# Sample tokens repeated four times over 128 partitions in the state-space branch of a hybrid decoder step

## What was changed

The 32 sample tokens are laid out four times over 128 rows (two sequences by four copies by four tokens make a strip of 32 rows). The sample parts of transposes, scores, decays and scores by values then have 128 rows, with the mask TRI keeping one copy. Marks, made once at the start from constants by four small products, tell which copies carry high and low parts, and which sequence of a strip is meant; GpSimd copies the repeated columns. A new state is a product with 32 rows, and four, on four strips and four banks, are issued one after another: after unit 19, and after unit 0 of the next group.

```diff
@@ -42,8 +42,9 @@
-NEW_STATES = {19: ((0, "T1", 5), (1, "A0", 8)), 20: ((2, "A1", 7), (3, "T0", 6))}
-LATE_STATES = {0: ((4, "A0", 9), (5, "A1", 8)), 1: ((6, "T0", 7), (7, "T1", 7))}
+REP = 4
+NEW_STATES = {19: ((0, "T1", 5), (2, "A0", 8)), 20: ((4, "A1", 7), (6, "T0", 6))}
+LATE_STATES = {0: ((1, "A0", 9), (3, "A1", 8)), 1: ((5, "T0", 7), (7, "T1", 7))}
@@ -143,7 +144,8 @@
         B3 = sb("b3", P, F32R)
-        BM3 = sb("b3_masked", NB * P, F32R)[:, :].rearrange("p (b n) -> p b n", b=NB)
+        BM3 = sb("b3_masked", 2 * P, F32R)[:, :].rearrange("p (j n) -> p j n", j=2)
+        XR = sb("xc_repeated", 5 * P)[:, :].rearrange("p (t n) -> p t n", n=P)
         X3 = sb("x3", GW, F32R)
@@ -351,6 +357,14 @@
             return ap.rearrange("p (b t) -> p b t", t=w)
+
+        def repeat(ap):
+
+            return smp(ap).unsqueeze(2).to_broadcast([ap.shape[0], NB, REP, NS])
+
+        def repeated(ap):
+
+            return ap.rearrange("p (b q t) -> p b q t", q=REP, t=NS)
@@ -510,7 +524,8 @@
             for bk in SIDE:
-                pe.sem_inc(bk.free, 1)
+                if bk is not A1:
+                    pe.sem_inc(bk.free, 1)
             wait(const_first, 16)
@@ -540,6 +555,11 @@
                 wait(const_in, 16)
+                if L == 0:
+                    wait(marks_laid, 1)
+                    for n in range(3):
+                        mm(A1.t[:, n:n + 1], XR[0:1, n, :], ONES[0:1, 0:1], start=True, stop=True)
+                    mm(A1.t[:, NSM:2 * NSM], XR[0:NSM, 4, :], TRI[0:NSM, NPR:T], start=True, stop=True).then_inc(marks_spread, 1)
                 for k, bk in ((2, YB), (3, YO)):
@@ -561,19 +581,20 @@
                     wait_alone(pe, "pe", T0.free, T0.in_pre(L, 1))
+                    wait(steps_repeated, L + 1)
                     for v, a in enumerate((DT0, AC0, W0)):
                         for c in range(3):
-                            n = P if c < 2 else NSM
-                            last = tr(T0.t[0:n, c * 96 + v * 32:c * 96 + v * 32 + 32], a[0:32, c * P:c * P + n], ID[0:32, 0:32])
+                            rows = a[0:32, c * P:c * P + P] if c < 2 else STEP_R[0:32, v, :]
+                            last = tr(T0.t[:, c * 96 + v * 32:c * 96 + v * 32 + 32], rows, ID[0:32, 0:32])
                     last.then_inc(T0.full, 1)
-                def new_state(g, b, bk, n):
-                    wait(bk.free, bk.in_grp(L, g, n))
-                    mm(bk.t[:, :], BM3[0:3 * NSM, b, :], X3[0:3 * NSM, :], start=True, stop=True).then_inc(bk.full, 1)
-
-                def late_states(g, step):
-                    for b, bk, n in LATE_STATES[step]:
-                        new_state(g, b, BANKS[bk], n)
+                def four_states(g, steps):
+                    four = [s for step in steps for s in steps[step]]
+                    for b, name, n in four:
+                        wait(BANKS[name].free, BANKS[name].in_grp(L, g, n))
+                    for b, name, n in four:
+                        r = 32 * (b // 2)
+                        mm(BANKS[name].t[:, :], BM3[r:r + 32, b % 2, :], X3[r:r + 32, :], start=True, stop=True).then_inc(BANKS[name].full, 1)
@@ -620,8 +641,8 @@
                                 m = MH[h % 6]
-                                last = mm(YB.t[64 * r:64 * r + 64, c * P:c * P + w], XDT[0:w, c, h * HD:(h + 1) * HD],
-                                          m[0:w, c * P:c * P + w], start=True, stop=True)
+                                last = mm(YB.t[64 * r:64 * r + 64, c * P:c * P + w], XDT[:, c, h * HD:(h + 1) * HD],
+                                          m[:, c * P:c * P + w], start=True, stop=True)
                         last.then_inc(YB.full, 1)
@@ -641,8 +662,8 @@
                         project(gunit(L, g, k), k % 2, fill(L, k % 2, 1 + (g * GRP_U + k) // 2))
-                        if k < 2 and g > 0:
-                            late_states(g - 1, k)
+                        if k == 0 and g > 0:
+                            four_states(g - 1, LATE_STATES)
                         if g == 0 and k == 0:
@@ -695,24 +716,25 @@
                             use(YO, 0)
+                            wait(xr_ready, it(L, g, 5, 0))
                             for c in range(3):
-                                w = P if c < 2 else NSM
-                                last = tr(YB.t[0:w, c * P:c * P + P], XC[:, 0, c * P:c * P + w], ID)
+                                last = tr(YB.t[:, c * P:c * P + P], XC[:, 0, c * P:c * P + P] if c < 2 else XR[:, 0, :], ID)
                             last.then_inc(YB.full, 1)
...
                                 w = P if c < 2 else NSM
-                                last = mm(YO.t[0:w, c * P:c * P + w], XC[:, 0, c * P:c * P + w], XC[:, 1, c * P:c * P + w],
-                                          start=True, stop=True)
+                                last = mm(YO.t[:, c * P:c * P + w], XC[:, 0, c * P:c * P + P] if c < 2 else XR[:, 0, :],
+                                          XC[:, 1, c * P:c * P + w], start=True, stop=True)
                             last.then_inc(YO.full, 1)
...
                                 bk, n = ((T0, 3), (T1, 3), (T0, 4))[c]
-                                w = P if c < 2 else NSM
                                 use(bk, n)
+                                if c == 2:
+                                    wait(xr_ready, it(L, g, 5, 4))
                                 for i in range(4):
-                                    last = tr(bk.t[0:w, i * P:i * P + P], XC[:, 2 + i, c * P:c * P + w], ID)
+                                    last = tr(bk.t[:, i * P:i * P + P], XC[:, 2 + i, c * P:c * P + P] if c < 2 else XR[:, 1 + i, :], ID)
                                 last.then_inc(bk.full, 1)
@@ -736,12 +758,10 @@
                             mm(T0.t[:, :], BT[:, 1, :], XW[:, 1, :], start=True, stop=True).then_inc(T0.full, 1)
-                        if k in NEW_STATES:
-                            if k == 19:
-                                wait(bm_ready, it(L, g))
-                                wait(x3_ready, it(L, g))
-                            for b, bk, n in NEW_STATES[k]:
-                                new_state(g, b, BANKS[bk], n)
+                        if k == 19:
+                            wait(bm_ready, it(L, g))
+                            wait(x3_ready, it(L, g))
+                            four_states(g, NEW_STATES)
                         if k == 21:
@@ -927,8 +946,7 @@
                     act.wait_ge(T0.full, T0.in_pre(L, 1))
-                    fn(TOK[:, 0:192], T0.t[:, 0:192], ACT.Copy)
-                    fn(TOK[0:NSM, 192:288], T0.t[0:NSM, 192:288], ACT.Copy).then_inc(tok_ready, 1)
+                    fn(TOK[:, :], T0.t[:, 0:288], ACT.Copy).then_inc(tok_ready, 1)
                     act.drain().then_inc(T0.free, 1)
@@ -961,12 +979,11 @@
                             fn(m[:, c * P:(c + 1) * P], bk.t[:, c * P:(c + 1) * P], ACT.Relu, scale=-1.0, bias=TGV[:, c, 1, h:h + 1])
-                        fn(m[0:NSM, NPR:T], bk.t[0:NSM, NPR:T], ACT.Relu, scale=-1.0, bias=TGV[0:NSM, 2, 1, h:h + 1])
+                        fn(m[:, NPR:T], bk.t[:, NPR:T], ACT.Relu, scale=-1.0, bias=TGV[:, 2, 1, h:h + 1])
                         fn(EA[i % 3][r:r + 64, :], bk.t[r:r + 64, P:T], ACT.Exp)
...
                         act.drain()
-                        fn(m[:, 0:NPR], m[:, 0:NPR], ACT.Exp, scale=-1.0)
-                        fn(m[0:NSM, NPR:T], m[0:NSM, NPR:T], ACT.Exp, scale=-1.0).then_inc(decay_ready, 1)
+                        fn(m, m, ACT.Exp, scale=-1.0).then_inc(decay_ready, 1)
@@ -1070,11 +1087,10 @@
                             act.wait_ge(att_done, it(L, g))
+                            act.wait_ge(marks_kept, 1)
                             act.wait_ge(YB.full, YB.in_grp(L, g, 0))
                             fn(BT[:, 0:2, :], YB.t[:, 0:2 * P].rearrange("p (c n) -> p c n", c=2), ACT.Copy)
-                            for q in range(2):
-                                last = fn(B3[q * NSM:(q + 1) * NSM, :], YB.t[0:NSM, 2 * P:3 * P], ACT.Copy)
-                            last.then_inc(bt_ready, 1)
+                            fn(B3[:, :], YB.t[:, 2 * P:3 * P], ACT.Copy, scale=CST[:, C_SEQ + 2:C_SEQ + 3]).then_inc(bt_ready, 1)
                         if k == 15:
@@ -1093,9 +1109,7 @@
                             act.wait_ge(xt_ready, it(L, g, 3, 2))
-                            for q in (0, 2):
-                                last = fn(X3[q * NSM:(q + 1) * NSM, :], XW[0:NSM, 2, :], ACT.Copy)
-                            last.then_inc(x3_hi, 1)
+                            fn(X3[:, :], XW[:, 2, :], ACT.Copy, scale=CST[:, C_SEQ:C_SEQ + 1]).then_inc(x3_hi, 1)
                         if k == 14:
@@ -1349,6 +1363,14 @@
                     nc.vector.tensor_copy(SEL4[96:P, :], CST[96:P, C_ID + 96:C_ID + P])
+                    dve.wait_ge(marks_spread, 1)
+                    marks = CST[:, C_SEQ:C_SEQ + 6].rearrange("p (n s) -> p n s", s=2)
```

(54 more changed lines are left out.)

## What the kernel has to compute

```python
cb = einsum('bclgn,bcsgn->bclsg', cc, bc)          # scores of C with B
m = cb[..., None] * decay * dtc[:, :, None]
y_diag = einsum('bclsgr,bcsgrp->bclgrp', m, xc)    # scores by values
st = einsum('bcsgn,bcsgr,bcsgrp->bcgrpn', bc, w_state, xc)   # new state
s_fin = exp(a_cum[:, :, -1]) * s0 + st             # one state per sequence
```

## Baseline

| what | value |
| --- | --- |
| median of 3 runs | 2083.15 us (2082.86 to 2083.20) |
| span of the profiled execution | 2078.8 us |
| TensorE products, busy | 2032.7 us, 98% of the span |
| TensorE weight loads, busy | 1968.9 us, 95% |
| VectorE, busy | 1387.3 us, 67% |
| ScalarE, busy | 1083.2 us, 52% |
| GpSimd, busy | 69.6 us, 3% |
| mean granted TensorE clock | 0.997 of full |
| chain that ended last, by engine | TensorE 90%, VectorE 6% |

### Profiler output for the unedited kernel

The page is one execution under the profiler, slowest core; times in us unless marked ns, Lnnn a source line. Parts: engine busy times, 40 slices in busy tenths (PEclk is TensorE's granted clock), DMA queues, the critical chain, the costliest instruction groups (busy, mean ns, idle before and its releaser), DMA issues.

```text
span 2078.8 us, 39278 instructions
## 1 busy us (share of the span) xinstructions
PE 2032.7 (98%) x15582; PEld 1968.9 (95%) x15582; DVE 1387.3 (67%) x2339; ACT 1083.2 (52%) x2151; POOL 69.6 (3%) x156
## 2 busy tenths in 40 slices
PE   6999999999999999999989999999999999999999
PEld 6999999999999999999989999999999999999999
DVE  7566866866776864447575668668678668544574
ACT  6556456456555643355465555564564566333543
POOL 1001000000000000000000100000000000000000
PEclk9999999999999999999999999999999999999999
DMA  5555654564564465556635536536545544655564
GB/s 187 178 189 176 207 184 135 191 199 142 163 218 149 138 215 186 178 173 200 195 125 167 185 126 212 188 131 211 184 134 191 197 144 137 226 178 179 168 203 136
DMA packets 117831, 365.30 MB, mean 176 GB/s; under 512 B 28320, under 2 KB 32240, under 8 KB 116496
## 3 DMA queue, kind: packets, MB, share of 16 engines
q1 hardware_dynamic: 110560, 335.43, 49.3%
q10 hardware_dynamic: 6048, 24.41, 3.1%
q0 software_dynamic: 1040, 2.95, 0.4%
HBM read 334.50 MB, written 32.01 MB: 176 GB/s over the span
## 4 chain that ended last, share of the span: by engine, by line
PE 90%; DVE 6%; ACT 1%; DVEq 1%; DMA 1%; issue 1%; ACTq 0%; SPq 0%
PE main L492 27%; PE main L494 26%; PE main L493 26%; DVE wlo L1245 1%; PE yb L623 1%; DVE conv_sum L1499 1%; DVE h_lo L1245 1%; PE yo L638 1%; PE yo L627 1%; PE t L715 1%; DVEq L1671 1%; DVE y_or_x L1673 1%; PE a L613 0%; DVE mix L1670 0%; PE a L691 0%
## 5 line engine op out<-in xcount | busy, mean ns | idle before, releaser
L492 PE MATMUL main<-h_hi,whi 128*128 128x288 f32 x3888 | 1163.9, 299 | 19.9 <-DVE h_lo L1245 13.4
L493 PE MATMUL main<-h_lo,whi 128*128 128x288 f32 x3888 | 1148.9, 295 | 0.0
L494 PE MATMUL main<-h_hi,wlo 128*128 128x288 f32 x3888 | 1145.4, 295 | 0.0
L1245 DVE TENSOR_TENSOR wlo<-raw,whi 128x1024 fp32r<-128x1024 f32 x568 | 691.3, 1222 | 344.7 <-ACT whi L838 331.0
L492 PEld LDWEIGHTS main<-h_hi,whi 128*128 128x128 f32 x3888 | 730.7, 188 | 35.5 <-issue 25.6
L838 ACT ACTIVATE whi<-raw 128x1024 fp32r<-128x1024 f32 x568 | 579.0, 1054 | 314.4 <-DMA raw<-wts 169.8
L493 PEld LDWEIGHTS main<-h_lo,whi 128*128 128x128 f32 x3888 | 732.1, 188 | 3.5 <-issue 1.9
L494 PEld LDWEIGHTS main<-h_hi,wlo 128*128 128x128 f32 x3888 | 733.6, 189 | 0.0
L1499 DVE SCALAR_TENSOR_TENSOR conv_sum<-conv_in,gpar_sb,conv_sum 128x312 f32<-128x312 f32 x144 | 90.2, 626 | 113.6 <-ACT conv_sum L1016 105.5
L492 PE MATMUL main<-yssd_hi,whi 128*128 128x288 f32 x512 | 151.8, 296 | 2.7 <-DVE yssd_lo L1245 2.7
L494 PE MATMUL main<-yssd_hi,wlo 128*128 128x288 f32 x512 | 151.6, 296 | 0.0
(11 more groups left out here) (282 smaller groups left out, 1845.8 us busy)
## 6 DMA issues: line engine op xcount, KB each, us to landing
raw<-wts SPq DMA_DIRECT2D x568, 512.0 KB, 3.6
work<-s_t SPq DMA_DIRECT2D x32, 512.0 KB, 5.4
ssm_s<-work ACTq DMA_DIRECT2D x8, 2048.0 KB, 8.4
y_or_x<-xs SPq DMA_DIRECT2D x16, 288.0 KB, 4.3
xs<-y_or_x ACTq DMA_DIRECT2D x6, 576.0 KB, 5.6
y_or_x<-x SPq DMA_DIRECT2D x4, 576.0 KB, 5.7
xs<-y_or_x POOLq DMA_DIRECT2D x4, 576.0 KB, 5.8
work<-kc_t SPq DMA_DIRECT2D x8, 256.0 KB, 3.9
```

The source lines that it names most:

```text
L492: mm(out, w_hi, x_hi_, start=start, stop=False)
L493: mm(out, w_hi, x_lo_, start=False, stop=False)
L494: return mm(out, w_lo, x_hi_, start=False, stop=stop)
L1245: return tt(dst, raw, hi.bitcast(F32), ALU.subtract)
```

## Expected

TensorE, busy for 98% of the span, was taken to bound the kernel. 2083.2 - 6 (state waves) - 5.4 (value products) + 1.5 (marks, copies, banks) = 2073.3 us, stated as 2073.5 us, range 2065 to 2081.

## Timing with the edit

Run time went up by 1.4%.

The changed kernel takes 2111.15 us (median of 4 runs, 2109.27 to 2112.89), the kernel before 2083.01 us in the same comparison: ratio 1.0135, 95% interval 1.0122 to 1.0147. It is 28 us slower.

The account below looks back on a forecast made before the run.

Parts of the forecast that it names:

- I allow 1.5 us: Cost added for the marks at the start, GpSimd's repeated copies before each layer's first turn, and four banks wanted at once.
- 0.73 us for a wave of four: New sample states: 0.48 us if row strips overlap plus 0.25 us entering and leaving, instead of 1.10 us; 6 us less.
- a step of their own: Value products with 32 rows lose the 0.17 us before their first weight load, in each of 32 pairs: 5.4 us less.
- The 11.4 us forecast: The savings: 6 us from state products in 16 waves and 5.4 us from the value products.
- a term that the prediction put at nothing: Transposes go by one each 0.11 us with either size; time taken from other engines should not come off the end.
- no wait was recorded where the change acts: TensorE's products there stand between projection products without recorded wait, so what leaves its queue should come off the end.
- The rival: Products in row strips don't overlap; waits of some 1 us come twice in each of 8 groups: 2089 us; slower: 0.07.

## Looking back

### Why the prediction was wrong

The forecast was 2073.5 us, with 2065 to 2081 us as the range; the measured time is 2111.15 us.

**The main cause.** The changed kernel issues all four late state products of a group at once, after unit 0 of the next group, and so needs four PSUM banks together. One of them, T1, still holds the sum of squares that the group norm reads; before, its product stood one unit later. TensorE waits for it six times, 23.5 us, and after five of the six runs at the 1.2 GHz level for some microseconds, which brings the six boundaries of groups from 124.1 to 156.9 us. With that one product moved back by a unit and all else kept, the changed kernel took 2079.57 us instead of 2111.15 us; with that one product moved forward in the kernel before and nothing else changed, 2107.52 us against 2082.26 us.

**The step that failed** is "I allow 1.5 us" for the marks, the repeated copies and "four banks wanted at once after the first unit of the next group". Those cost some 39 us (32.8 us where one group follows another, six times, and 6.0 us at the start); the one bank by itself gave back 31.6 us of them when its product was moved. The bank was named but not looked up. The kernel before had the answer, in VectorE's and ScalarE's timeline at the first boundary:

```profile
225.49 1.06 ACT L838 ACTIVATE whi<-raw 128x1024 fp32r<-128x1024 f32 x1 [3.65 <-DMA raw<-wts]
...
226.57 1.28 ACT L853 ACT_TABLE_LOAD   x1
...
228.53 1.28 ACT L857 ACT_TABLE_LOAD   x1
229.82 0.45 ACT L857 ACTIVATE rs<-rs_v 128x288 f32<-128x288 f32 x1
```

```profile
228.49 0.46 DVE L1262 TENSOR_SCALAR rs_a<-t 128x288 f32<-128x288 f32 x1 [0.68 <-ACT rs_v L855]
230.30 0.46 DVE L1266 TENSOR_TENSOR rs_v<-rs 128x288 f32<-128x288 f32 x1 [1.35 <-ACT rs L857]
```

T1 comes free when the VectorE instruction at 230.30 us has run, at about 230.8 us. It waits for ScalarE, which came to the norm only after the high part of a weight half, whose data landed late, and then loads two tables of 1.28 us each. The two state products after unit 0 start at 227.44 us in the same trace. A product for T1 there is 3 us early, whatever its form. That TensorE had no recorded wait at this place said only that the order of the program hid the norm behind unit 1.

**The clock** was left out of the sum. A wait of TensorE was priced at its own length; the half clock behind it added 9.3 us beyond the 23.5 us of waits in the changed kernel, and 11.2 us to 16.8 us of waits with the product moved in the kernel before.

**The start.** The marks, constants that say which rows hold which copy, come from four tiny products and went into the same 1.5 us. But VectorE stands for them 9.5 us ahead of the low parts that TensorE needs next; TensorE then waits 2.1 us and its clock falls. With VectorE reading them only after it had made the low parts of four weight halves, the kernel took 2074.78 us instead of 2079.57 us, 4.8 us less.

**What was right.** Products on different row strips, each on its own 32 rows, do overlap, which the prediction had taken from column strips. It put 0.73 us for a wave of four, with entering and leaving the strips, and 0.55 us for a pair of 96-row products. Measured by the stops in the projection stream, after unit 18 without states and after unit 19 with them, a wave of four adds 0.53 us (1.37 to 1.90 us), and a pair added 0.56 us after unit 19 (1.51 to 2.07 us) and 0.46 us by itself after unit 20. That the 32-row value products carry a step of their own is borne out too: the weight loads' idle time on that line fell from 10.8 to 5.3 us, and a y pair, the scores by values of two heads, from 0.82 to 0.68 us, 4.5 us in 32 where 5.4 us was put.

**What was luck.** Inside the groups 13.1 us were saved, and with both waits taken away the kernel is at 2074.78 us, near the forecast of 2073.5 us. The terms do not agree as well as the sums do. The 11.4 us forecast hold all 16 waves, and only eight lie inside the groups. There 4.1 us come from a term that the prediction put at nothing: in the kernel before, the transposes of x after unit 14 waited 0.29 us for VectorE in each group, and the stop there fell from 1.79 to 1.28 us. The prediction said that no wait was recorded where the change acts, and that what is taken from other engines would not come off the end. Why VectorE is earlier there was not followed. The late waves gave nothing in return: as three and one they made the six boundaries 0.3 us dearer each, and the four of the last group of a layer hold the projection up for 1.18 us, 0.46 us of it a wait for ScalarE, where they did so for 1.19 us before.

**The rival** that was named, products that don't overlap plus waits of 1 us, had the wrong half: they do overlap, and the waits are 3.9 us, six instead of sixteen. Its own terms (64 times 0.23 us in place of 17.6 us, 32 steps of 0.17 us, 16 waits of 1 us, less the 5.4 us) add up to some 2096 us and not to 2089 us.

**Open.** Some 3 us at the ends of the layers, which the kernels with the new forms have, were not followed. Whether a fourth bank other than T1 would keep the full wave and avoid the wait was not tried. Why one wait of 3.40 us was followed by the full clock and one of 2.17 us by 0.63 is not shown either.

### What to carry to other kernels

Where products are grouped so that they run together, each needs its bank at that time: for every bank, read from the trace of before when its last reader ends, and compare it with the new time of the product, since a wait that the old order hid appears in no view of waits. The Trainium skill, TensorEngine Tiling (Array Packing), under "Gotcha 1: PSUM Pressure", says that row tiles write to different banks; here that pressure, not the tiles, set the time. A gap in a full TensorE can cost more than its length, because the clock may fall behind it: here 1.6 to 1.9 us more for each gap of 2.2 to 4.7 us, on the mean of six, with ten of the twelve gaps followed by a lower clock.

### What the runs showed of the hardware

- Four products of 32 rows and 512 columns on four strips started within 0.01 us of each other, and the next projection product started 0.43 us after the first; on two strips, two on each, 0.66 us.
- In a stream of projection products that start every 0.13 us, one product of 32 rows made the distance 0.65 us, three on three strips 0.66 us, and two products of 96 rows 0.60 us.
- Of six waits of TensorE of 3.3 to 4.7 us, five were followed by a granted clock of 0.50 to 0.58 over the next 4 us and one, of 3.40 us, by 1.00, with TensorE busy throughout. Of six waits of 2.2 to 3.8 us, five were followed by 0.50 to 0.69 and one, of 2.44 us, by 1.00.
